# Attention of a two-layer decoder trunk put on one step clock: even projections, value products a step later, a prologue that overlaps the first scores

## The chip, the cores and the metric

The program runs on the eight cores of one Trainium2 chip; each core computes one of the eight sequences of the batch, and the cores exchange nothing. The metric is device time in microseconds of the slowest core. Engines are named as the profile names them: PE (TensorE), DVE (VectorE), ACT (ScalarE), POOL (GpSimd) and SP (SyncE, which only issues DMAs here).

## What is computed

Two layers over 2048 tokens of width 1024. The part of a layer that the change touches, from the reference:

```python
h = rms_norm(x, attn_norm_g[l]); proj = h @ w_in[l]
u_pool, dq, dk, dv, fq, fk, fv, fz, gz = jnp.split(proj, split_idx, axis=-1)
y_pool = pool_mixer(u_pool, pool_w[l], pool_scale[l])        # windows 2, 4, 8, 16
dq, dk = rms_norm(...), rms_norm(...)                        # per head of 64, then partial rotary
lam = exp(sum(lp[0]*lp[1])) - exp(sum(lp[2]*lp[3])) + lam_init
o_diff = diff_attention(q1, q2, k1, k2, dv, lam)             # 4 heads, softmax(s1) - lam*softmax(s2)
o_diff = rms_norm(o_diff, diff_subln_g[l]) * (1.0 - lam_init)
fq, fk = rms_norm(...), rms_norm(...)
logf = log_sigmoid(fz + fox_forget_b[l]); F = cumsum(logf)
o_fox = forgetting_attention(fq, fk, fv, logf)               # 8 heads, logits + F_t - F_s
```

The branches are then gated, merged and projected, and a mixture of experts and a per-layer embedding follow; nothing of that is touched.

## The kernel before

The activations of a core, h transposed, lie in `hT` (8 blocks of 128 channels by 2048 tokens). Attention is done in eight **units**: 0 to 3 are the four heads of differential attention, 4 to 7 are pairs of heads of forgetting attention. A unit is first projected: for each of 16 token tiles eight matmuls of 384 columns give q, k and v (`proj_pe`, a tile in two halves of four matmuls, L657). VectorE copies the tile out of its bank (`raw_dve`, L671 and L673 or L675). Four tiles are a group; its norm goes square (ACT, L682), sum (DVE, L692), root (ACT, L700 and L702), multiply (DVE, L709), gains and rotary (POOL, L719 or L727 to L733), then eight transposes on PE (`qk_pe`, "K", L766) and a copy (`qk_dve`, L771).

Then come the **steps** of a unit, 36 in units 0 to 3 and 40 in units 4 to 7: a step is one pair of a query tile T and a key block. For it PE makes the scores (`score_pe`, L788 and L792, or L799 and L802) into one of two pairs of banks, ACT the exponential (`exp_act`, L815, L817, L822, L824), PE the value products (`value_pe`, L846 or L853) into banks 4 and 5. Query tile T of units 0 to 3 ends at steps 0, 2, 5, 9, 14, 20, 27 and 35, of units 4 to 7 at 3, 11, 23 and 39; then `out_dve` (L871 to L891, or L899 and L903) reads the output banks and frees them, `subnorm_pool` and `subnorm_dve` scale, and four transposes ("Y", `y_pe`, L930) with a copy (L935) put the result into `yT`.

While unit u takes its steps, the tiles of unit u+1 are projected between scores and values. All these side jobs (P a projection tile, K, Y, and U and W, the two products of the pooling branch in units 4 to 7) take turns in two banks, 6 and 7; a job waits until the job two before it has been copied out. What each engine does is written out step by step in `attention_pe`, `attention_act`, `attention_dve` and `attention_pool`; every engine takes its list in order, and an engine that waits holds everything behind it. The lists of before place two halves of a projection in steps 1, 3, 6, 10, 15 and 21 and one in the others until step 25 (until 28 in units 4 to 7), with K eight steps behind the end of a group. The square of a group stands in the step in which its last tile ends.

Ahead of unit 0 stands a **prologue** without scores: all 16 tiles of unit 0, its four norms, lambda (a DMA of diff_lambda that SP issues after the last transpose of the norm, four small DVE operations, an exponential) and the forget sums (two products, a chain of fifteen adds of eight columns on DVE, one more product). POOL also issues the weight loads (`unit_load`, three DMAs of 256 KB; `weights_convert`, the experts' weights to bf16 in DRAM).

Of the kernel before, what the change touches and what calls it, by code (L numbers as in the profile page):

```python
# [7 lines left out]
F32 = mybir.dt.float32  # L8
# [9 lines left out]
NT = 16  # L18
# [40 lines left out]
def emit(nc, NL, layer0, table):  # L59
# [38 lines left out]
    with es:  # L98
# [44 lines left out]
        sel_last = sb("sel_last", [128, 128], F32)  # L143
# [25 lines left out]
        carry = TB1f[:, 128:256].rearrange("p (t c) -> p t c", c=8)  # L169
        lamt = TB1f[:, 256:512]  # L170
# [94 lines left out]
        fz_mm, z_dve, z_act, zsum_mm, G_dve, Gsel_mm = (sig(n) for n in ("fz_mm", "z_dve", "z_act", "zsum_mm", "G_dve", "Gsel_mm"))  # L265
# [23 lines left out]
        START_STEPS = ({1, 3, 6, 10, 15, 21}, {4, 12, 24})  # L289
        HALVES = ([], [])  # L290
        for kd, n in ((0, 26), (1, 29)):
            for i_ in range(n):
                HALVES[kd].extend([i_] * (2 if i_ in START_STEPS[kd] else 1))
        GROUP_END = [[HALVES[kd][8 * g + 7] for g in range(4)] for kd in range(2)]
        K_AT = tuple({GROUP_END[kd][g] + 8: g for g in range(4)} for kd in range(2))
        Y_AT = ({7: 0, 14: 1, 25: 2}, {7: 0, 16: 1, 28: 2})
        POOL_STEP = {n: (4 + n // 4, (5, 14, 26, 33)[n % 4]) for n in range(16)}
        U_AT = {(u, i): divmod(n, 4) for n, (u, i) in POOL_STEP.items()}
        UD_AT = {(u, i + 1): divmod(n, 4) for n, (u, i) in POOL_STEP.items()}
        W_AT = {(u, i + 5): divmod(n, 4) for n, (u, i) in POOL_STEP.items()}  # L300

# [3 lines left out]
        def kind(u):  # L305
            return 0 if u < 4 else 1

        def halves(u, i):
            return [h for h in range(32) if HALVES[kind(u)][h] == i] if u < 7 else []

        def tiles_done(u, i):
            return [h // 2 for h in halves(u, i) if h % 2]

        def groups_done(u, i):
            return [t // 4 for t in tiles_done(u, i) if t % 4 == 3] if i >= 0 else []

        def tile_end(u, i):
# [6 lines left out]
        def bank_jobs():
            jobs = []
            for t in range(NT):
                jobs.append(("P", 0, t))
                if t % 4 == 3 and t > 4:
                    jobs.append(("K", 0, t // 4 - 1))
            jobs.append(("K", 0, 3))  # L330
            for u, i in FLAT:
                if u < 7 and i in K_AT[kind(u)]:
                    jobs.append(("K", u + 1, K_AT[kind(u)][i]))
                if i == 3 and u:
                    jobs.append(("Y", u - 1, 3))
                if i in Y_AT[kind(u)]:
                    jobs.append(("Y", u, Y_AT[kind(u)][i]))
                if (u, i) in W_AT:
                    jobs.append(("W",) + W_AT[u, i])
                if (u, i) in U_AT:  # L340
                    jobs.append(("U",) + U_AT[u, i])
                for h in halves(u, i):
                    if h % 2 == 0:
                        jobs.append(("P", u + 1, h // 2))
            jobs.append(("Y", 7, 3))
            return jobs

        JOBS = bank_jobs()
# [1481 lines left out]
```

## Time and profile before

| | |
|---|---|
| median of 3 runs | 3105.79 us (3101.50 to 3151.06) |
| span of the profiled execution, slowest core | 3093.8 us (cores 3061.8 to 3093.8) |
| busy over the span | PE 82%, PEld 43%, DVE 49%, ACT 39%, POOL 29% |
| chain that ended last | PE 62%, DVE 12%, issue 11%, ACT 6%, DMA 5%, POOL 3% |

The span is that of one profiled execution, from the first to the last instruction of its slowest core; the runs' times are taken without a profile. Busy shares are means over stages that differ: in the product stages behind attention PE is busy almost throughout, in attention four fifths. The chain is followed back from the last instruction, each time to what released it; "issue" is time in which an engine waited for nothing that the profile shows. PEclk is the granted clock of TensorE, 1.00 for 2.4 GHz; at 1.2 GHz a matmul takes twice as long and counts as busy all the time. "Idle before" a row is the time its engine stood still just ahead of it, and the name behind the arrow is what released it last.

### The profile page before, as it was taken

How to read it: one execution, taken by the hardware profiler on the slowest of the kernel's cores; microseconds unless marked ns; L12 is line 12 of the kernel's file. 1: busy time of each engine (PE TensorE's matmuls, PEld its weight loads, DVE VectorE, ACT ScalarE, POOL GpSimd, SP SyncE). 2: the span in 40 equal slices, each digit the busy share in tenths (PEclk: the TensorE clock that was granted, in tenths of full speed). 3: DMA queues.
4: the chain of work that ended last, by engine and by line, in shares of the span. 5: the costliest groups of instructions: out<-in, count | busy, mean ns of one | idle time of the engine just before them, and what ended most of it. 6: DMA issues, size and time to landing. Idle time of an engine off the chain costs nothing.

```text
span 3093.8 us, 52483 instructions; the slowest of 8 cores (3061.8 to 3093.8 us)
## 1 busy us (share of the span) xinstructions
PE 2551.6 (82%) x17861; PEld 1320.7 (43%) x17861; DVE 1514.4 (49%) x2970; ACT 1213.5 (39%) x1705; POOL 899.0 (29%) x1038
## 2 busy tenths in 40 slices
PE   3688888878999679996766888788789995999967
PEld 2355544443444334443333555444434443444433
DVE  3566654443454723333755666544434546233356
ACT  4255555563212422222542555555622124222234
POOL 4243344330111232212433343443311013222131
PEclk9799999989999879998987999999899997999989
DMA  7445444334633175657343333333255332666473
GB/s 151 43 48 65 54 52 56 45 43 67 118 40 36 63 211 198 203 179 177 78 128 52 52 52 52 53 56 61 37 94 86 40 38 89 225 206 202 155 185 127
DMA packets 212351, 302.78 MB, mean 98 GB/s; under 512 B 154992, under 2 KB 163712, under 8 KB 203392
## 3 DMA queue, kind: packets, MB, share of 16 engines
q0 software_dynamic: 179008, 215.53, 37.9%
q1 hardware_dynamic: 33088, 83.90, 7.5%
q8 instruction: 153, 2.51, 0.3%
q14 instruction: 102, 0.84, 0.1%
HBM read 340.57 MB, written 104.96 MB: 144 GB/s over the span
## 4 chain that ended last, share of the span: by engine, by line
PE 62%; DVE 12%; issue 11%; ACT 6%; DMA 5%; POOL 3%; DVEq 1%; ACTq 0%; another core or an unknown queue 0%; POOLq 0%; SPq 0%
PE PSa L1128 9%; PE PSa L657 7%; PE PSa L1449 6%; PE PSa L1471 6%; PE PSa L1454 6%; PE PSa L1133 5%; PE PSa L846 4%; PE PSa L1551 3%; DMA wsl<-w_branch 3%; PE PSa L573 2%; PE PSa L788 2%; PE PSa L1144 2%; PE PSa L799 2%; PE PSa L853 2%; DVE sm L692 1%
## 5 line engine op out<-in xcount | busy, mean ns | idle before, releaser
L657 PE MATMUL PSa<-wsl,hT 128*128 128x384 bf16 x2048 | 434.4, 347 | 39.2 <-DVE x_sb L673 18.6
L1128 PE MATMUL PSa<-hT,wsl 128*128 128x512 bf16 x1536 | 369.1, 384 | 19.6 <-DMA wsl<-w_branch 17.5
L1160 ACT ACTIVATE TB<-PSa 128x512 bf16<-128x512 f32 x192 | 114.7, 597 | 454.0 <-PE PSa L1128 452.3
L657 PEld LDWEIGHTS PSa<-wsl,hT 128*128 128x128 bf16 x2048 | 186.2, 103 | 198.5 <-issue 121.7
L815 ACT ACTIVATE x_sb<-PSa 128x1024 bf16<-128x1024 f32 x224 | 225.6, 1021 | 87.5 <-PE PSa L788 86.8
L846 PE MATMUL PSa<-x_sb 128*128 128x129 bf16 x2176 | 185.9, 232 | 85.5 <-ACT x_sb L815 42.3
L822 ACT ACTIVATE x_sb<-PSa 128x1024 bf16<-128x1024 f32 x224 | 223.3, 1022 | 57.9 <-PE PSa L799 55.1
L1128 PEld LDWEIGHTS PSa<-hT,wsl 128*128 128x128 bf16 x1536 | 150.8, 99 | 206.2 <-issue 29.9
L1496 DVE TENSOR_TENSOR TFa<-TFa,PSa 128x512 f32<-128x512 f32 x112 | 77.0, 688 | 286.3 <-PE PSa L1454 280.7
L846 PEld LDWEIGHTS PSa<-x_sb 128*128 128x128 bf16 x2176 | 149.7, 103 | 146.6 <-issue 128.7
L671 DVE COPY TFa<-PSa 128x256 f32<-128x256 f32 x256 | 107.8, 421 | 193.6 <-PE PSa L657 193.4
L1471 PE MATMUL PSa<-R,yT 128*128 128x512 bf16 x896 | 198.5, 383 | 4.0 <-DVE yT L1499 3.8
L1133 PE MATMUL PSa<-yT,wsl 128*128 128x512 bf16 x768 | 198.1, 380 | 0.0
L853 PE MATMUL PSa<-R,x_sb 128*128 128x65 bf16 x2176 | 127.9, 200 | 66.8 <-ACT x_sb L822 30.9
L1181 DVE TENSOR_TENSOR TB<-TB,PSa 128x512 bf16<-128x512 bf16 x128 | 88.1, 688 | 162.3 <-PE PSa L1133 158.3
L1108 POOL DMA_DIRECT2D wsl<-w_in x48 | 42.5, 886 | 422.8 <-PE PSa L1133 404.3
L853 PEld LDWEIGHTS PSa<-R,x_sb 128*128 128x128 bf16 x2176 | 107.2, 102 | 129.5 <-issue 109.2
L1551 PE MATMUL PSa<-wsl,hT 128*128 128x512 bf16 x512 | 125.4, 389 | 42.9 <-ACT hT L450 42.9
L757 POOL TENSOR_TENSOR R<-x_sb 128x260 bf16<-128x260 f32 (+3 forms) x64 | 137.4, 2167 | 66.7 <-PE PSa L853 66.7
L682 ACT ACTIVATE x_sb<-TFa 128x1024 bf16<-128x1024 f32 x64 | 67.6, 1057 | 226.7 <-DVE x_sb L673 132.6
L719 POOL TENSOR_TENSOR x_sb<-TFa,qkg 128x1024 bf16<-128x1024 f32 x32 | 75.2, 2350 | 251.1 <-DVE TFa L709 225.2
L1482 ACT COPY TFa<-PSa 128x512 f32<-128x512 f32 x56 | 32.8, 586 | 280.4 <-PE PSa L1444 163.5
(264 smaller groups left out, 4534.9 us busy)
## 6 DMA issues: line engine op xcount, KB each, us to landing
wgu_s<-moe_w_gu POOLq DMA_DIRECT2D x16, 2048.0 KB, 19.9
wsl<-w_in POOLq DMA_DIRECT2D x96, 256.0 KB, 5.3
y_s<-PR SPq DMA_DIRECT2D x38, 512.0 KB, 4.5
x_sb<-x SPq DMA_DIRECT2D x8, 2048.0 KB, 11.3
wdn_s<-moe_w_dn POOLq DMA_DIRECT2D x16, 1024.0 KB, 24.3
y_s<-yT SPq DMA_DIRECT2D x18, 512.0 KB
h_s<-yT SPq DMA_DIRECT2D x32, 256.0 KB, 2.4
x_s<-x_sb SPq DMA_DIRECT2D x4, 2048.0 KB, 7.3
```

Source lines behind the costliest of these rows:

```text
L657: ins = e.matmul(bk[:, 0:384], hT[:, k, tsl(t)], wv[:, k, 0:384], start=(k == 0), stop=(k == 7))
L757: ins = e.tensor_tensor(VP[T % 4][:, 0:n], Vf[u % 2][:, 0:n], decay[:, u - 4, 0:n, :, T].unsqueeze(3).to_broadcast([128, n, 2, 65]), ALU.mult)
L815: e.activation(P, PSa[:, b0:b0 + 2, :].rearrange("p b c -> p (b c)"), AF.Exp, scale=0.125).then_inc(*e_act.up(li, u, i))
L822: e.activation(P, PSa[:, b0:b0 + 2, :].rearrange("p b c -> p (b c)"), AF.Exp, scale=0.125).then_inc(*e_act.up(li, u, i))
L846: ins = e.matmul(pb[4 + j][:, a * 129:(a + 1) * 129], P[:, at:at + 128], Vd[u % 2][:, kb, :], start=(kb == 0 and a == 0), stop=(kb == 2 * ...
L853: ins = e.matmul(pb[4 + a][:, j * 65:(j + 1) * 65], P[:, at:at + 128], VP[(2 * T + j // 2) % 4][:, m, a, :], start=(m == 0 and j == 0), st ...
L1128: ins = e.matmul(pb[bg], wv[:, k, :], hT[:, k, qsl(q)], start=(k == 0), stop=(k == 7))
L1133: ins = e.matmul(pb[bb], wv[:, 8 + k, :], yT[:, n * 4 + k, qsl(q)], start=(k == 0), stop=(k == 3))
L1449: ins = e.matmul(pb[2 * fc], wv[:, k, fc * 128:(fc + 1) * 128], hTs[j % 2][:, k, :], start=(k == 0), stop=(k == 7))
L1454: ins = e.matmul(pb[2 * fc + 1], wv[:, k, 256 + fc * 128:256 + (fc + 1) * 128], hTs[j % 2][:, k, :], start=(k == 0), stop=(k == 7))
L1471: ins = e.matmul(pb[4 + ix % 3], ACT4[j % 2][:, c, tt * 128:(tt + 1) * 128], WD[c // 2][:, c % 2, cg * 512:(cg + 1) * 512], start=(c == 0) ...
L1551: ins = e.matmul(pb[ba], hT[:, k, tsl(t)], wv[:, k, :], start=(k == 0), stop=(k == 7))
```

## The change

- **One clock.** A step number n runs from −30 to 303 over all units; each engine's list asks tables by n what stands there.
- **Prologue.** Unit 0's 32 halves are spread from n = −30 to 5, so that 13 of its 16 tiles stand ahead of, and three among, the first steps. A score waits only for the K group that its tile needs (before: for group 3). Lambda is loaded with the other parameters into a buffer of its own and computed at n = −14 to −8. The forget products come at n = 2, and their sums on DVE at n = 3 as four shifted adds of 128 columns, one more add and three copies; the third product is gone.
- **Even projections.** The 32 halves of unit u+1 go evenly over the steps from 6 of unit u to 5 of unit u+1, with two cells in the step two after the end of a query tile (where the next tile's first values stand). In units 4 to 6 the pooling products, now in halves too, three a unit, are mixed in; unit 7 has the other seven.
- **Values.** `value_pe` of step n−1 stands at the end of step n, outputs and all that follows a step later.
- **Norms.** With the last tile of a group ending in step n, the square stands at n+1 (before n), the sum at n+3 (n+2), the root at n+4 (n+3), multiply and gains at n+5 (n+4), K at n+9 (n+8). A pool tile's halo copy stands at n, its copy out at n+1, its sums at n+2.
- **POOL.** The conversion of expert weights goes from step 0 of a unit to step 1, `unit_load` from 0 to 7 (now behind the conversion), the pooling weights from 0 to 22.

Core of the diff (line numbers shift: the L657 of before is L674 after, L766 is L783, L788 is L806, L846 is L864):

```diff
-        START_STEPS = ({1, 3, 6, 10, 15, 21}, {4, 12, 24})
...
-        K_AT = tuple({GROUP_END[kd][g] + 8: g for g in range(4)} for kd in range(2))
-        POOL_STEP = {n: (4 + n // 4, (5, 14, 26, 33)[n % 4]) for n in range(16)}
...
+        def room(n):
+            return 2 if tile_end(n - 2) is not None else 1
+
+        def spread(parts, lo, hi):
+            cells = [n for n in range(lo, hi) for _ in range(room(n))]
+            return [(cells[k * len(cells) // len(parts)], part) for k, part in enumerate(parts)]
+
+        def proj_parts(u):
+            return [("P", u, t, half) for t in range(NT) for half in range(2)]
...
+        def fill_parts():
+            placed = spread(proj_parts(0), -LEAD, START[0] + EDGE)
+            for u in range(7):
+                parts = proj_parts(u + 1)
+                if u >= 4:
+                    for at, two in zip((26, 16, 6), reversed(pool_parts(3 * (u - 4), 3 * (u - 3)))):
+                        parts[at:at] = two
+                placed += spread(parts, START[u] + EDGE, START[u + 1] + EDGE)
+            tail = [part for two in pool_parts(9, 16) for part in two]
+            return placed + spread(tail, START[7] + EDGE, STEPS - 9)
...
+        K_AT = {n + 9: v for n, v in GROUPS_AT.items() if v}
+        W_AT = {n + 5: v for n, v in U_AT.items() if v}
...
+        def step_jobs(n):
+            jobs = [("K", u, g) for u, g in K_AT.get(n, [])]
+            if n in Y_AT:
+                jobs.append(("Y",) + Y_AT[n])
+            if n == FORGET_STEP:
+                jobs.append(("F", 0, 0))
+            jobs += [("W", g, q) for g, q in W_AT.get(n, [])]
+            parts = PARTS.get(n, [])
+            ends = [part for part in parts[0:1] if part[3]]
+            return ends + jobs + parts[len(ends):]
...
         def score_pe(e, li, u, i):
             g = flat_no[(u, i)]
-            if i == 0:
-                e.wait_ge(*k_copy.at(li, u, 3))
+            T, m = (DSTEPS if u < 4 else FSTEPS)[i]
+            if m == 0 and (u >= 4 or T % 2 == 0):
+                e.wait_ge(*k_copy.at(li, u, T if u >= 4 else T // 2))
...
         def attention_pe(e, li):
...
+            for n in SPAN:
+                if n >= -1 and n + 1 < STEPS:
+                    score_pe(e, li, *FLAT[n + 1])
+                for job in step_jobs(n):
...
+                if n >= 1:
+                    value_pe(e, li, *FLAT[n - 1])
...
         def attention_act(e, li):
...
+                for u, g in groups_at(n - 1):
+                    square_act(e, li, u, g)
+                for u, g in groups_at(n - 4):
+                    rstd_act(e, li, u, g)
...
         def attention_dve(e, li):
...
+                if tile_end(n - 2) is not None:
+                    out_dve(e, li, *tile_end(n - 2))
...
+                for u, g in K_AT.get(n, []):
+                    qk_dve(e, li, u, g)
+                if n in Y_AT:
+                    yT_dve(e, li, *Y_AT[n])
+                for u, t in RAW_AT.get(n, []):
+                    raw_dve(e, li, u, t)
+                for u, g in groups_at(n - 3):
+                    sum_dve(e, li, u, g)
+                for u, g in groups_at(n - 5):
+                    norm_qk_dve(e, li, u, g)
```

TensorE in the prologue of layer 0 before, from the first projection to the first score: projections (L657), forget products (L529, L530, L533), K transposes (L766), scores (L788).

```order
L657 MATMUL PSa<-wsl,hT 128x384 x48
L529 MATMUL PSa<-TB,tri_f 128x128
L530 MATMUL PSa<-TB,ones_f 128x128
L657 MATMUL PSa<-wsl,hT 128x384 x16
L766 MATMUL PSa<-ident_b,x_sb 128x128 x8
L657 MATMUL PSa<-wsl,hT 128x384 x32
L766 MATMUL PSa<-ident_b,x_sb 128x128 x8
L657 MATMUL PSa<-wsl,hT 128x384 x16
L533 MATMUL PSa<-Gc,sel_last 128x128
L657 MATMUL PSa<-wsl,hT 128x384 x16
L766 MATMUL PSa<-ident_b,x_sb 128x128 x16
L788 MATMUL PSa<-x_sb 128x256 x2
```

The same place after the change (L674 projections, L783 K transposes, L806 and L810 scores and their mask, L864 values).

```order
L674 MATMUL PSa<-wsl,hT 128x384 x64
L783 MATMUL PSa<-ident_b,x_sb 128x128 x8
L674 MATMUL PSa<-wsl,hT 128x384 x24
L783 MATMUL PSa<-ident_b,x_sb 128x128 x8
L674 MATMUL PSa<-wsl,hT 128x384 x12
L806 MATMUL PSa<-x_sb 128x256 x2
L806 MATMUL PSa<-x_sb 128x128 x2
L810 MATMUL PSa<-negm,ident_b 128x128 x4
L674 MATMUL PSa<-wsl,hT 128x384 x4
L806 MATMUL PSa<-x_sb 128x256 x4
L674 MATMUL PSa<-wsl,hT 128x384 x4
```

Before, 128 matmuls and four K groups stand ahead of the first score; after, 100 matmuls and two K groups, and the forget products are behind it.

ScalarE at the end of a group while unit 1 takes its steps 3 to 9, before: exponentials (L815 full, L817 of a tile's last step), square (L682), root (L700, L702). The group's last tile ends in step 5.

```order
L815 ACTIVATE x_sb<-PSa 128x1024 x2
L817 ACTIVATE x_sb<-PSa 128x2x384
L682 ACTIVATE x_sb<-TFa 128x1024
L815 ACTIVATE x_sb<-PSa 128x1024 x3
L700 ACTIVATE sm<-sm,eps_t 128x16
L702 ACTIVATE sm<-sm 128x16
```

The same engine in steps 10 to 17 of unit 1 after the change (L833 and L835 exponentials, L699 square, L717 and L719 root); the group's last tile ends in step 13.

```order
L833 ACTIVATE x_sb<-PSa 128x1024 x4
L835 ACTIVATE x_sb<-PSa 128x2x384
L699 ACTIVATE x_sb<-TFa 128x1024
L833 ACTIVATE x_sb<-PSa 128x1024 x3
L717 ACTIVATE sm<-sm,eps_t 128x16
L719 ACTIVATE sm<-sm 128x16
```

The square moved from behind the exponential of the step in which its tile ends to behind that of the next step; the root still stands three exponentials behind the square.

VectorE in step 16 of unit 0 after the change: output of tile 4 (L889 to L909), raw copies of a projection tile (L688, L690) and the group's sum (L709), which the root waits for.

```order
L889 RECIPROCAL sm<-PSa 128x4
L893 TENSOR_SCALAR sm<-sm,lam 128x2
L896 TENSOR_TENSOR x_sb<-PSa,sm 128x256
L902 SCALAR_TENSOR_TENSOR x_sb<-PSa,sm,x_sb 128x128 x2
L909 SCALAR_TENSOR_TENSOR x_sb,sm<-x_sb 128x128 x2
L688 COPY TFa<-PSa 128x256
L690 CAST x_sb<-PSa 128x128
L709 TENSOR_REDUCE sm<-x_sb 128x16
```

The output, the copies and the sum fall into one step here; in the same unit before, a transposed output's copy stood between them too.

## Rows read from the trace of the kernel before

**Rows 1.** The page's head.

```profile
span 3093.8 us, 52483 instructions; the slowest of 8 cores (3061.8 to 3093.8 us)
```

**Rows 2.** Windows by stage: start:end, length, busy us of each engine, PEclk, DMA.

```profile
62.50:128.20 65.70, 34.95 (x182) 19.11 (x180) 28.02 (x71) 8.51 (x16) 23.40 (x35) 0.76 0.22 19
128.20:205.80 77.60, 63.81 (x616) 39.16 (x613) 45.89 (x133) 40.81 (x49) 28.93 (x39) 0.89 0.46 51
205.80:425.40 219.60, 183.71 (x1872) 113.46 (x1872) 140.76 (x408) 120.12 (x144) 86.15 (x112) 0.95 0.50 56
425.40:666.50 241.10, 195.91 (x1792) 109.95 (x1789) 111.06 (x244) 133.64 (x181) 88.14 (x50) 0.92 0.51 62
666.50:728.00 61.50, 44.73 (x439) 23.33 (x440) 23.25 (x46) 39.15 (x49) 21.32 (x13) 0.84 0.25 22
850.00:900.00 50.00, 50.00 (x233) 22.70 (x232) 32.08 (x47) 5.38 (x9) 4.01 (x5) 1.00 0.30 38
1599.20:2256.00 656.80, 521.64 (x4886) 304.48 (x4886) 349.59 (x901) 342.30 (x437) 248.71 (x247) 0.90 0.31 51
205.80:266.00 60.20, 50.44 (x520) 31.11 (x519) 40.42 (x123) 31.92 (x39) 21.43 (x31) 1.00 0.57 67
```

**Rows 3.** Timeline of PE, prologue of layer 0: start, us, [idle before <-releaser].

```profile
62.52 4.54 PE L657 MATMUL PSa<-wsl,hT 128*128 128x384 bf16 x16
74.09 8.17 PE L657 MATMUL PSa<-wsl,hT 128*128 128x384 bf16 x32 [7.03 <-DVE x_sb L673]
...
125.12 1.01 PE L766 MATMUL PSa<-ident_b,x_sb 128*128 128x128 bf16 x8 [9.17 <-POOL x_sb L733]
```

**Rows 4.** Timeline of DVE, prologue of layer 0.

```profile
70.07 0.22 DVE L500 TENSOR_TENSOR TB<-TB 128x64 f32<-128x64 f32 x1 [10.30 <-DMA TB<-diff_lambda]
...
79.81 0.28 DVE L673 CAST x_sb<-PSa 128x128 bf16<-128x128 f32 x1
...
85.97 5.77 DVE L553 TENSOR_TENSOR TB<-TB,Gend 128x8 f32<-128x8 f32 x15
```

**Rows 5.** Timeline of POOL, the last of group 0's gains.

```profile
88.29 0.44 POOL L733 TENSOR_TENSOR x_sb<-x_sb 128x128 bf16<-128x128 f32 x1
```

**Rows 6.** Waits of PE, 127 to 731 us: in total, times, longest.

```profile
PE PSa L846 <- ACT x_sb L815: 21.5, 16, 3.0
PE PSa L846 <- DVE x_sb L884: 20.5, 22, 2.0
PE PSa L853 <- ACT x_sb L822: 15.6, 22, 1.4
PE PSa L930 <- ACT PR L592: 12.5, 6, 2.3
```

**Rows 7.** Waits of ACT in the same stretch.

```profile
ACT x_sb L682 <- DVE x_sb L675: 47.9, 16, 5.5
```

**Rows 8.** Timeline of PE, unit 1, at full clock.

```profile
216.32 0.81 PE L657 MATMUL PSa<-wsl,hT 128*128 128x384 bf16 x4
216.97 0.62 PE L846 MATMUL PSa<-x_sb 128*128 128x129 bf16 x8
217.53 0.39 PE L788 MATMUL PSa<-x_sb 64*128 64x256 bf16 x4
217.85 0.82 PE L657 MATMUL PSa<-wsl,hT 128*128 128x384 bf16 x4
```

**Rows 9.** Timeline of DVE, an output of unit 1 and the copy behind it.

```profile
240.12 0.18 DVE L871 RECIPROCAL sm<-PSa 128x4 f32<-128x4 f32 x1 [0.35 <-PE PSa L846]
...
241.13 0.61 DVE L884 SCALAR_TENSOR_TENSOR x_sb<-PSa,sm,x_sb 128x128 f32<-128x128 f32 x2 [0.17 <-DVE x_sb L878]
...
242.35 0.42 DVE L671 COPY TFa<-PSa 128x256 f32<-128x256 f32 x1
```

**Rows 10.** The page's costliest groups: busy, mean ns | idle before.

```profile
L815 ACT ACTIVATE x_sb<-PSa 128x1024 bf16<-128x1024 f32 x224 | 225.6, 1021 | 87.5 <-PE PSa L788 86.8
```

**Rows 11.** The page's DMA issues: KB each, median us to landing.

```profile
wgu_s<-moe_w_gu POOLq DMA_DIRECT2D x16, 2048.0 KB, 19.9
```

More of the change, by code:

```diff
@@ L142, in emit @@
         tri_f = sb("tri_f", [128, 128], F32)
[L143 removed]
+        lamt_sb = sb("lamt", [128, 256], F32)
         mhalf = sb("mhalf", [128, 1], F32)
@@ L303, in nsteps, with tile_end @@
             return 36 if u < 4 else 40
[L305 to L317, printed above, removed]
+        def tile_end(n):
+            if not 0 <= n < STEPS:
+                return None
+            u, i = FLAT[n]
@@ L318, in tile_end @@
             for T, last in (DLAST if u < 4 else FLAST).items():
                 if last == i:
-                    return T
+                    return u, T
             return None
[L324 to L346, printed above, removed]
@@ L348, in emit, with pool_parts @@
-        JOBS = bank_jobs()
+        def room(n):
[5 more added lines that the diff above has]
+            return [("P", u, t, half) for t in range(NT) for half in range(2)]
+        def pool_parts(lo, hi):
+            return [[("U", g, q, half) for half in range(2)] for g, q in POOL_PARTS[lo:hi]]
@@ new lines, in emit, with groups_at @@
+        Y_AT = {START[u] + i: (u, g) for u in UNITS for i, g in (((8, 0), (15, 1), (26, 2)) if u < 4 else ((8, 0), (17, 1), (29, 2)))}
+        Y_AT.update({START[u] + 5: (u - 1, 3) for u in UNITS if u})
+        FORGET_STEP = 2
+        SPAN = range(-LEAD, STEPS)
+        def groups_at(n):
+            return GROUPS_AT.get(n, [])
+        def step_jobs(n):
[8 more added lines that the diff above has]
+            return ends + jobs + parts[len(ends):]
@@ new lines, in attention_dve @@
+            for n in SPAN:
+                if n == -LEAD:
+                    forget_logit_dve(e, li)
+                if tile_end(n - 2) is not None:
+                    out_dve(e, li, *tile_end(n - 2))
+                if n == -14:
+                    lambda_sums_dve(e, li)
+                if n == -8:
+                    lambda_dve(e, li)
+                for u, g in K_AT.get(n, []):
[8 more added lines that the diff above has]
+                    norm_qk_dve(e, li, u, g)
+                if n == FORGET_STEP + 1:
+                    forget_sum_dve(e, li)
+                if n == 13:
+                    decay_of(e, li)
+                for g, q in U_AT.get(n, []):
+                    pool_halo_dve(e, li, g, q)
+                for g, q in U_AT.get(n - 2, []):
+                    pool_u_dve(e, li, g, q)
+                if tile_end(n - 3) is not None and tile_end(n - 3)[0] < 4:
+                    subnorm_dve(e, li, *tile_end(n - 3))
@@ L1048, in attention_pool @@
             e.wait_ge(*rope_pool.at(li, 3))
[L1049 to L1056 removed]
+            for n in SPAN:
+                u, i = FLAT[n] if n >= 0 else (-1, -1)
+                if i == 1:
                     if u < 7:
```

253 lines of the change are left out of this document (99 added, 154 removed).

## Prediction

> **What bounds it now.** I read the page's head first: the profiled core took 3093.8 us [rows 1], 12.0 us under the median of the runs, 3105.79. All sums below are made against 3093.8; at the end 12 is added. Then the windows by stage [rows 2]. The change touches only attention, which runs from the first projection (62.5 us) to the first branch product (728 us) in layer 0 and from 1599.2 to 2256 in layer 1: 65.7 + 599.8 + 656.8 = 1322.3 us, 43% of the span. In layer 0's body TensorE is busy 63.81 + 183.71 + 195.91 + 44.73 = 488.2 of 599.8 us while VectorE, ScalarE and GpSimd are busy about half of it. So TensorE is the engine to fill, and its time splits in three:
>
> - idle: 599.8 − 488.2 = 111.6 us;
> - busy at half rate: the granted clock is 0.89, 0.95, 0.92 and 0.84 in the four stretches [rows 2]. A mean clock c between the two levels 2.4 and 1.2 GHz means that a share 2(1−c) ran at half rate and took twice as long, so busy × (1−c) is excess: 7.0 + 9.2 + 15.7 + 7.2 = 39 us;
> - work at full clock: 488.2 − 39 = 449 us.
>
> In the 65.7 us ahead of it (sixteen projection tiles of unit 0, nothing else) TensorE is busy 34.95 us at clock 0.76, some 27 us of full-clock work.
>
> **The prologue.** The rows of TensorE there show one wait of 7.03 us after two tiles and one of 9.17 before the last transposes [rows 3]. VectorE's rows tell the first: it stood 10.30 us for the DMA of diff_lambda, issued only when the last norm transpose was done, and with it the raw copies that free the two projection banks [rows 4]. The fifteen chained adds of the forget sums take 5.77 us more in the same queue [rows 4]. The second wait is the chain of a group's norm: raw copy (ends 80.09 for tile 3), square, sum, root, multiply on three engines, then GpSimd's gains (end 88.73 [rows 5]): 8.7 us.
>
> After the change lambda's load is out of the way, the forget sums are five to eight wide operations at step 3, and the first score stands behind only 13 tiles and K groups 0 and 1. Working through: start at 62.5. A tile costs 4.54/2 = 2.27 us cold [rows 3] and 1.3 warm (0.65 a half [rows 8]). Four tiles end near 70, the raw copy at 70.6; the norm chain takes 8.7, plus 1.0 because copies of later tiles are queued between, so 80.3; transposes (1.01 cold [rows 3], some 0.6 warm) and copy, 1.3 together, give 81.6. The order has K ahead of tile 7's raw copy on VectorE, and tile 8 waits for that copy: 82.3. Three tiles, partly cold, to 88. Group 1's chain started at 82.3: 92.0, K 0.6, then three halves at 0.9: first score near 95.2, its exponential 1.1 later, at 96.3 instead of 128.2. So the prologue becomes 33 us instead of 65; TensorE still idles some 9 us in it. Six halves (6 × 0.65 = 3.9 us) move into the body.
>
> **The body.** Nothing of TensorE's work goes away: 449 + 4 = 453 us. What changes is the 112 us idle and the 39 us of excess. The wait table of TensorE [rows 6] names them:
>
> 1. Values waiting for an exponential: 21.5 + 15.6 = 37 us. ScalarE's table says why: its square waits 47.9 us for raw copies of units 4 to 7 alone, of the tile that ended in the same step [rows 7], and the next exponential is queued behind it. The change puts the square one step later (about 1.53 us: score 0.32, half a tile 0.65, values 0.56 [rows 8]), and the raw copy is done by then. And the values of step n−1 now stand at step n: exponential k is wanted only at the head of step k+1 (by the score that reuses its bank). Window: two steps less one score, 2.7 us, for 1.02 us of work [rows 10]. But the root on ScalarE still waits for VectorE's sum, and where a tile end falls on that step VectorE has out, raw and sum in a row, as the order shows: 2.23 + 0.55 + 1.2 [rows 9] = 4.0 us, 4.3 from the step's head with the hand-over, root done about 4.9, the exponential behind it at 5.9, wanted at 4.7. That is 1.1 us twice in each of units 0 to 3: 9 us. With 3 for the bursts of the other units I leave 12 of 37.
> 2. Values of a new tile waiting for the output banks (20.5 us [rows 6]). From reciprocal to the end of the last read is 1.62 us [rows 9], plus 0.25 of hand-over. The step now offers score 0.32 and two halves, 1.63. So 0.25 remains where both cells are filled, 0.7 where the plan fills one, and at a unit's start, where tiles 7, 0 and 1 end within three steps and VectorE also has raw and a 1.2 us norm in between, 0.7 + 1.6 + 0.7. Sum for a unit 4.7, for four 19: no gain. The value delay hides nothing here, since both the end of a tile and the start of the next are late by the same step.
> 3. Transposes of K waiting for the gains: nine steps behind the data instead of eight, yet the norm is at five instead of four, so the gap stays four steps, and steps get shorter. I leave 6.
> 4. Y waiting for ScalarE's copy of a pool tile (12.5 us [rows 6]): that copy waited for the halo, which is now one step earlier. Near 0; 2 left.
> 5. Forget sums at VectorE step 3, just ahead of the outputs of tile 1: about 3 us of copies and adds behind raw, 5 us in all for one stall a layer, where the body had none.
> 6. Unit 7 has seven pool tiles where it had four: ScalarE has 40 exponentials there, seven copies and seven scales. Both engines come near 45 us; I take 52 for a unit that took 61.5. Idle 6.
>
> Together 12 + 19 + 6 + 2 + 5 + 6 = 50 us idle instead of 112. The half-rate excess: the first 60.2 us of unit 1 ran at clock 1.00, against 0.95 over units 1 to 3 [rows 2], so its tail (steps 26 to 35, without projections) had what there was. That tail is now filled evenly. I take 15 instead of 39 and keep 5 to 39 as bounds. Body: 453 + 50 + 15 = 518 us, prologue 33, so 551 a layer instead of 665.5 and 656.8 [rows 2].
>
> Costed at nothing: the moves of loads to steps 1, 7 and 22 on GpSimd's queue. A unit's weights leave at step 7 behind a conversion whose larger part lands 19.9 us after issue by the median [rows 11] and are wanted 35 to 39 steps later, over 50 us. If that cover went, each microsecond late would stall all projections. The earlier diff_lambda load hides behind the norms ahead of attention. ScalarE's exponentials stay as many and as long.
>
> The Trainium skill's page "TensorE: Matmul & The Clock Gate" (Part 1) speaks against the change: it says that once three cores of a die run dense matmuls, a current limiter takes the die to 13/16 of the clock. Here the stretch 850 to 900 us is 50.00 of 50.00 us busy on a chip with all eight cores at work, and its granted clock is 1.00 [rows 2]. By the rule, 453 us of work would become 558 a layer; by the row it stays 453, and I take the row.
>
> **Sum.** 1322.3 − 2 × 551 = 220 us less: 3094 − 220 = 2874, with 12 added 2886. I give **2885 us**.
>
> **Rivals.**
>
> - *The waits only move.* The plan is even, but each lateness finds another queue: idle stays 112 and the excess 39. Then only the prologue pays, 2 × (32 − 4) = 56 us: 3050. For it: tile ends did not improve in my own count. Against: squares behind the wrong copy are behind a large part of today's waits for exponentials, and the tail is cold for a reason that is removed. 0.1.
> - *ScalarE becomes the bound in units 4 to 6.* It is busy 133.64 of 241.1 us there [rows 2], 45 a unit; TensorE's work is (195.91 − 15.7)/3 = 60 a unit, 58 with one pool tile fewer. If the bursts (square, root, two pool copies) don't fit, a unit takes 70 instead of about 64: 6 × 6 = 36 us more, 2921. 0.15.
> - *Denser products cost clock.* If the whole body ran at the worst clock that a stretch of it has now, 0.84 [rows 2], the excess would be 453 × 0.16 = 72 us instead of 15: 2 × 57 = 115 us more, 3001. Against it stands the row of 850 to 900, busy throughout at 1.00. 0.03. The page of the Trainium skill named above would make it 105 us a layer and 3096.
> - *Slower than before: weights late.* Place: the first projection of unit u+2, queued since step 7 behind the conversion. The load is issued seven steps (11 us) later than now. It is slower than before only if each of the twelve loads keeps TensorE for over 220/12 = 18 us, that is, lands some 70 us after issue; 20 us for the conversion ahead of it is far from that. 0.03.
>
> **Numbers.** The forecast case (0.69) has its own range: idle 35 and excess 5 give 493 + 31, that is 1048 for two layers and 2832; idle 80 and excess 30 give 563 + 36, 1198 and 2982. The ScalarE case lies inside. Unforeseen bursts are likelier than unforeseen gains, but each of my waits also partly hides another, which pulls the low end to 2815. Range 2815 to 2985; above it lie the other three rivals. What a measurement here can tell from no change is about 2%, 62 us: faster means under 3044. Chances: faster 0.91 (the forecast, ScalarE, and more than half of the first and third rival), within 2% 0.06, slower 0.03.
>
> **What would show it.** (a) From the first projection to the first exponential 33 us in both layers, with two waits of 4 to 5 us for K and no wait for diff_lambda. (b) ScalarE's squares waiting for raw copies of units 4 to 7: from 47.9 us to under 10. (c) TensorE's waits for exponentials near 12 us a body, and those for the output banks still near 20. (d) No cold tail: granted clock 0.97 or more in every unit. (e) Diff units near 65 us, units 4 to 6 near 64, unit 7 near 52. The prediction is wrong if idle in the body stays over 90 us, or if the clock falls though idle falls. The stages outside attention should not change.

## The result, and the profile after

The changed kernel took 2997.74 us (median of 4 runs, 2994.02 to 3007.7), the kernel before 3103.64 beside it (median of 4, 3096.62 to 3151.06). That is 106 us less by the medians; the ratio is 0.9679, 95% interval 0.9652 to 0.9706, which is 100 us of 3104. I had forecast 220; 2998 lies above my range. Some runs took up to 11% longer, with a lower clock on the four cores of one die; the ratios, this one too, and all times from here on leave them out, which leaves two runs of e3 and of e11 and one of e7.

In the profiled execution core 0 was the slowest with 3006.0 us, 88 under the span of before. From the first projection to the first branch product its two layers took 609.5 + 606.8 us, where those of before took 665.5 + 657.5: 107 us less, as by the medians. The rest of the span's difference is the stretch between the two attentions, 888 us on this core against 871 on the profiled core of before; on the other seven cores it takes 858 to 872 us and in the kernel before 859 to 873, so that stage did not change. The windows by stage of core 0, with the columns of [rows 2]; the first two are the prologue and unit 0 of layer 0, then units 1 to 3, 4 to 6 and 7, then prologue and body of layer 1:

```profile
62.50:98.80 36.30, 24.98 (x125) 13.12 (x124) 14.91 (x38) 6.38 (x11) 12.53 (x21) 0.81 0.49 55
98.80:171.10 72.30, 59.73 (x613) 37.19 (x612) 47.81 (x141) 40.34 (x50) 27.47 (x39) 0.95 0.46 49
171.10:392.80 221.70, 184.22 (x1888) 115.52 (x1887) 141.25 (x411) 118.99 (x146) 82.36 (x116) 0.95 0.46 52
392.80:596.00 203.20, 170.49 (x1735) 102.91 (x1751) 112.72 (x223) 130.67 (x173) 92.05 (x55) 0.97 0.67 74
596.00:670.00 74.00, 50.76 (x506) 28.83 (x511) 51.36 (x77) 44.15 (x60) 27.79 (x15) 0.90 0.23 20
1558.00:1595.10 37.10, 24.83 (x131) 13.05 (x128) 15.42 (x40) 6.35 (x12) 14.31 (x24) 0.80 0.51 65
1595.10:2165.00 569.90, 468.08 (x4734) 286.07 (x4756) 353.81 (x852) 333.72 (x427) 229.75 (x225) 0.94 0.34 56
```

The first projection of this run starts at 61.80 us, in layer 1 at 1559.53, so the prologues take 37.0 and 35.6 us from there to the first exponential, where 33 was forecast: this half of the argument held. The body of layer 0 takes 571.2 us instead of my 518. TensorE is busy 465.2 of them, so it idles 106 us, not 50; and busy time by (1 − clock) gives 3.0 + 9.2 + 5.1 + 5.1 = 22 us of excess from half rate, not 15. That leaves 443 us of work at full clock, 10 under my 453. TensorE's waits in that body, which answer to [rows 6] (L864 is now the value product, L674 the projection, L593 the pool product, L902 the read that frees the output banks):

```profile
PE PSa L864 <- DVE x_sb L902: 35.4, 24, 3.8
PE PSa L674 <- DVE x_sb L788: 12.9, 3, 4.7
PE PSa L674 <- DVE x_sb L692: 12.0, 11, 2.1
PE PSa L593 <- ACT PR L604: 9.3, 3, 8.2
PE PSa L806 <- ACT x_sb L833: 6.2, 10, 1.0
```

The waits for exponentials are all but gone. What is left hangs on VectorE: its outputs, its copies and, one engine further (L604 waits for L619), its work on the pool tile. VectorE is busy only about 353 of 571 us. Why it is late is seen where its timeline and GpSimd's are laid side by side. VectorE (start, us, line), an output of unit 1:

```profile
229.83 0.17 DVE L889 RECIPROCAL sm<-PSa 128x4 f32<-128x4 f32 x1
230.11 1.78 DVE L893 TENSOR_SCALAR sm<-sm,lam 128x2 f32<-128x2 f32 x1
231.80 0.41 DVE L896 TENSOR_TENSOR x_sb<-PSa,sm 128x256 f32<-128x256 f32 x1
```

and GpSimd, the gains of a group, at the same time:

```profile
228.68 1.41 POOL L744 TENSOR_TENSOR x_sb<-TFa,x_sb 128x256 f32<-128x256 f32 x2 [7.35 <-DVE TFa L726]
230.04 1.82 POOL L746 TENSOR_TENSOR x_sb<-TFa,qkg 128x768 bf16<-128x768 f32 x1
```

L893 scales two numbers a partition, 0.23 us by the median, and takes 1.78 us here: it ends when L746 does. TensorE stood 1.88 us for this output. The same in unit 7, VectorE's three sums of a pool tile and GpSimd's multiplies for the decay (undisturbed, one of the three sums takes 0.71):

```profile
622.63 9.84 DVE L629 TENSOR_TENSOR PR<-PR 128x527 f32<-128x527 f32 x3
632.64 0.69 DVE L640 SCALAR_TENSOR_TENSOR PR<-PR 128x512 bf16<-128x512 f32 x1 [0.17 <-DVE PR L629]
```

```profile
624.05 7.86 POOL L774 TENSOR_TENSOR R<-x_sb 128x1820 bf16<-128x1820 f32 x2
```

Behind these 9.84 us stood ScalarE's copy of the next pool tile (8.42 us) and TensorE (8.2, the longest wait of its L593 above). The same sums in units 4 to 7 of layer 0, grouped by form (busy, mean ns | idle before), before the change and after it:

```profile
L611 DVE TENSOR_TENSOR PR<-PR 128x527 f32<-128x527 f32 x16 | 11.3, 708 | 46.0 <-ACT PR L592 46.0
L611 DVE TENSOR_TENSOR PR<-PR 128x526 f32<-128x526 f32 x12 | 8.5, 707 | 1.3
```

```profile
L629 DVE TENSOR_TENSOR PR<-PR 128x527 f32<-128x527 f32 x16 | 14.5, 908 | 4.9 <-ACT PR L604 4.9
L629 DVE TENSOR_TENSOR PR<-PR 128x526 f32<-128x526 f32 x12 | 16.1, 1343 | 1.3
L629 DVE TENSOR_TENSOR PR<-PR 128x524 f32<-128x524 f32 x8 | 10.5, 1313 | 0.8
```

In the kernel before, none of the forty sums in layer 0 overlapped with GpSimd's multiplies. The even plan put its pool tiles beside them. I call *excess* what VectorE's operations took above the median of their line while an operation of GpSimd ran beside them, summed from the trace: in units 4 to 7 of layer 0 it was under 4 us before and is some 27 after; in units 0 to 3 it is some 20 us in both kernels.

Unit lengths of layer 1, from a unit's first exponential to the next unit's (unit 7 to 1.0 us behind the start of its last), read from the starts of ScalarE's exponentials:

| kernel | 0 | 1 | 2 | 3 | 4 | 5 | 6 | 7 |
|---|---|---|---|---|---|---|---|---|
| before | 76.7 | 73.2 | 71.6 | 73.2 | 79.2 | 78.2 | 79.4 | 58.4 |
| forecast | 65 | 65 | 65 | 65 | 64 | 64 | 64 | 52 |
| after | 72.4 | 71.7 | 70.2 | 78.5 | 65.4 | 69.7 | 68.0 | 72.2 |
| e1 | 72.5 | 71.8 | 70.2 | 78.5 | 73.1 | 82.9 | 86.1 | 76.0 |
| e2 | 72.7 | 71.8 | 70.2 | 78.5 | 65.4 | 61.8 | 65.7 | 61.9 |
| e3 | 70.6 | 67.2 | 66.4 | 72.7 | 62.1 | 69.3 | 68.0 | 69.1 |
| e5 | 72.6 | 71.8 | 70.2 | 78.5 | 67.6 | 68.7 | 71.0 | 73.2 |
| e6 | 72.5 | 71.8 | 70.2 | 78.5 | 73.6 | 74.2 | 77.6 | 65.9 |
| e10 | 79.5 | 78.4 | 78.9 | 86.1 | 66.7 | 75.0 | 75.7 | 80.4 |
| e13 | 69.7 | 67.3 | 66.4 | 72.6 | 62.1 | 61.9 | 68.5 | 61.3 |

### The profile page after: what moved, and what is told of

It reads as the page before. It is cut to its first block, busy times and chain, and to the rows that moved or that the text cites. A ratio compares the mean times of both kernels' runs of the same rounds, so it can differ in the third digit from the quotient of the medians.

```text
span 3006.0 us, 52290 instructions; the slowest of 8 cores (2967.3 to 3006.0 us)
## 1 busy us (share of the span) xinstructions
PE 2484.1 (83%) x17665; PEld 1310.3 (44%) x17857; DVE 1553.6 (52%) x2952; ACT 1209.7 (40%) x1705; POOL 887.7 (30%) x1037
## 4 chain that ended last, share of the span: by engine, by line
PE 63%; DVE 12%; issue 10%; DMA 7%; ACT 4%; POOL 4%; DVEq 0%; ACTq 0%; POOLq 0%; SPq 0%
PE PSa L1129 10%; PE PSa L674 9%; PE PSa L1450 6%; PE PSa L1472 6%; PE PSa L1455 6%; PE PSa L1134 5%; PE PSa L1552 3%; DMA wsl<-w_branch 3%; PE PSa L864 3%; PE PSa L817 2%; DVE PR L629 2%; PE PSa L806 2%; PE PSa L1145 2%; PE PSa L871 2%; PE PSa L584 1%
## 5 line engine op out<-in xcount | busy, mean ns | idle before, releaser
L674 PE MATMUL PSa<-wsl,hT 128*128 128x384 bf16 x2048 | 434.3, 345 | 65.8 <-DVE x_sb L788 25.9
L833 ACT ACTIVATE x_sb<-PSa 128x1024 bf16<-128x1024 f32 x224 | 221.8, 1020 | 111.8 <-PE PSa L806 111.7
L674 PEld LDWEIGHTS PSa<-wsl,hT 128*128 128x128 bf16 x2048 | 180.7, 101 | 184.5 <-issue 113.8
L864 PE MATMUL PSa<-x_sb 128*128 128x129 bf16 x2176 | 180.4, 227 | 68.7 <-DVE x_sb L902 68.7
L688 DVE COPY TFa<-PSa 128x256 f32<-128x256 f32 x256 | 107.7, 421 | 243.0 <-PE PSa L674 242.9
L864 PEld LDWEIGHTS PSa<-x_sb 128*128 128x128 bf16 x2176 | 146.2, 101 | 119.8 <-issue 101.1
L1472 PEld LDWEIGHTS PSa<-R,yT 128*128 128x128 bf16 x896 | 87.6, 99 | 112.7 <-issue 12.6
L1486 ACT ACTIVATE TFa<-PSa 128x512 f32<-128x512 f32 x112 | 66.9, 597 | 173.6 <-PE PSa L1450 173.5
## 6 DMA issues: line engine op xcount, KB each, us to landing
wdn_s<-moe_w_dn POOLq DMA_DIRECT2D x16, 1024.0 KB, 23.5
```

The lines of the kernel that those rows point to most:

```text
L674: ins = e.matmul(bk[:, 0:384], hT[:, k, tsl(t)], wv[:, k, 0:384], start=(k == 0), stop=(k == 7))
L833: e.activation(P, PSa[:, b0:b0 + 2, :].rearrange("p b c -> p (b c)"), AF.Exp, scale=0.125).then_inc(*e_act.up(li, u, i))
L864: ins = e.matmul(pb[4 + j][:, a * 129:(a + 1) * 129], P[:, at:at + 128], Vd[u % 2][:, kb, :], start=(kb == 0 and a == 0), stop=(kb == 2 * ...
L1472: ins = e.matmul(pb[4 + ix % 3], ACT4[j % 2][:, c, tt * 128:(tt + 1) * 128], WD[c // 2][:, c % 2, cg * 512:(cg + 1) * 512], start=(c == 0) ...
```

## The experiments

Each starts from the changed kernel. Ratios are to the kernel before, run on the same chip; the changed kernel's is 0.968.

**e1, four pool tiles in every late unit.**

```diff
-for at, two in zip((26, 16, 6), reversed(pool_parts(3 * (u - 4), 3 * (u - 3)))):
+for at, two in zip((28, 20, 12, 4), reversed(pool_parts(4 * (u - 4), 4 * (u - 3)))):
...
-            tail = [part for two in pool_parts(9, 16) for part in two]
-            return placed + spread(tail, START[7] + EDGE, STEPS - 9)
+            tail = [part for two in pool_parts(12, 16) for part in two]
+            return placed + spread(tail, START[7] + EDGE, STEPS - 16)
```

> The sixteen tiles of the pooling branch stand four in each of units 4 to 7 again, instead of three, three, three and seven; everything else as in the changed kernel. Theory A (unit 7 is too full: its pool tiles form one serial chain halo, copy, sums, product, and the chain is longer than the steps between them): unit 7 falls from 72.2 us to about 60 (58.5 in the kernel before, with four tiles), units 4 to 6 grow by one tile of TensorE work, 1.9 us each, net 6 us a layer, 12 in all: about 2986. Theory B (each pool tile costs its stall wherever GpSimd multiplies the values for the decay at the same time): the time only moves between the units, unit 7 gives 12 and units 4 to 6 take 12: 2998.

Measured 3080 us, ratio 0.996 (0.9939 to 0.9982): 82 us slower than the changed kernel, which neither theory had. Unit 7 did not fall, units 5 and 6 rose to 83 and 86. The new places hit GpSimd's multiplies still more often; the excess in units 4 to 7 is 49.5 us. One pool tile of unit 6, VectorE and then GpSimd; in the first row one of the two sums alone took 7.98 us:

```profile
559.50 8.79 DVE L629 TENSOR_TENSOR PR<-PR 128x527 f32<-128x527 f32 x2
```

```profile
558.38 8.53 POOL L774 TENSOR_TENSOR R<-x_sb 128x780 bf16<-128x780 f32 x4
```

**e2, light decay multiplies.**

```diff
-ins = e.tensor_tensor(VP[T % 4][:, 0:n], Vf[u % 2][:, 0:n], decay[:, u - 4, 0:n, :, T].unsqueeze(3).to_broadcast([128, n, 2, 65]), ALU.mult)
+lo = 0 if u == 4 else 57
+ins = e.tensor_tensor(VP[T % 4][:, 0:n, :, lo:65], Vf[u % 2][:, 0:n, :, lo:65], decay[:, u - 4, 0:n, :, T].unsqueeze(3).to_broadcast([128, n, 2, 65 - lo]), ALU.mult)
```

> GpSimd multiplies only 8 of the 65 columns of the decayed values in units 5 to 7 (unit 4 in full), so part of the computation is left out and the output is another; waits and signals stay. Theory B (VectorE's pool sums are stretched while GpSimd's large multiply runs, 9.84 us instead of 2.32 and 5.12 instead of about 1.5, and copy, projection and raw copies wait behind them): the sums take 2.4 us or less everywhere, unit 7 falls from 72.2 to about 62, units 5 and 6 from 67.8 to about 64: 18 us a layer, 36 in all, about 2962. Theory A (the chain in unit 7 is what is long): the sums may be quicker, the unit stays near 70: 2990 or more.

Measured 2957, ratio 0.9554 (0.9518 to 0.9589), against 2962 forecast. Unit 7 takes 61.9 us, unit 5 61.8; the excess is 4.9. The clock of unit 7 rose from 0.89 (the first row, after) to 0.97 (e2): part of the half-rate time had come with the stalls.

```profile
596.00:659.00 63.00, 43.28 (x401) 23.84 (x405) 46.88 (x69) 35.69 (x49) 27.04 (x14) 0.89 0.21 15
```

```profile
587.20:640.00 52.80, 40.82 (x401) 23.01 (x405) 36.31 (x70) 35.97 (x50) 14.58 (x14) 0.97 0.23 17
```

**e3, light gains.** The lines show units 1 to 3; in units 4 to 7, 32 of a tile's 256 columns are left.

```diff
...
+w = 48 if u == 0 else 6
-qkg[0][:].rearrange("p (h d) -> p h d", h=4)[:, :, 16:64].unsqueeze(1).to_broadcast([128, 4, 4, 48]), ALU.mult)
+qkg[0][:].rearrange("p (h d) -> p h d", h=4)[:, :, 16:16 + w].unsqueeze(1).to_broadcast([128, 4, 4, w]), ALU.mult)
```

> GpSimd's gain multiplies are cut to an eighth of their columns for units 1 to 7 (the rotated columns of units 1 to 3 stay whole), so part of the computation is left out and the output is another. Theory C (at each unit's start, GpSimd's gains, 4.1 us, stand ahead of the root of tile 0's norm, and VectorE's own norm behind that root; and VectorE is slowed while they run): the three waits of 0.70, 1.67 and 3.29 us for the output banks in the first steps of units 1 to 4 fall to about 0.7, 1.6 and 0.7, and the other waits for the output banks (35.4 us a layer in all) fall to near 20: 15 us a layer, 30 in all, about 2968. Theory D (the waits come from VectorE's own queue of out, raw and norm): at most 5 us a layer, 2988 or more.

Two runs, 2947 and 2955 us: 47 less, more than the 30 of theory C. Units 1 to 3 lose 4 to 6 us each, and the excess in units 0 to 3 falls from some 20 us to 6. This run takes GpSimd's queue and its hold on VectorE away together; e7 looks at the second alone. The queue alone was not measured: a version with the root of the output norm on VectorE (e4) gave no result.

**e5 and e6, pool tiles at other steps.** The insertion places become (24, 20, 14) in e5, and (22, 18, 12, 4) in e6, where the tail of unit 7 has four tiles at steps of its own.

> The pool tiles stay three in each of units 4 to 6 and seven in unit 7, but those of units 4 to 6 stand where GpSimd has no decay multiply: their sums on VectorE come at steps 24, 32 and 39 of a unit instead of 15, 28 and 1. Nothing else is changed. Theory B (a VectorE operation that reads and writes SBUF alone stands still while GpSimd's multiplies run, and the pool tile's copy, the projection banks and the output banks wait behind it): units 5 and 6 lose the stalls of 6 to 7 us at step 5 and 3.7 at step 14, about 5 us each, and unit 7 the one at its step 5, about 4: 14 us a layer, about 2970. Theory A (only the seven tiles of unit 7 cost): 2992 or more.

> Four pool tiles in each of units 4 to 7, as in e1, but with their sums at steps 13, 23, 31 and 37 (in unit 7 at 12, 23, 28, 33), between GpSimd's decay multiplies. Theory B: e1 was slow only because its tiles hit the multiplies; the excess of VectorE's operations beside GpSimd's, 27.4 us in units 4 to 7 of the changed kernel and 49.5 in e1, falls under 8 as in e2 (4.9), units 4 to 6 take 63 to 66 us, unit 7 about 60: near e2, 2960. Rival: four tiles a unit are too many for these units' chains wherever they stand: units 5 and 6 stay above 72 us as in e1, 3040 or more.

e5: 3012, ratio 0.9732 (0.9714 to 0.975), a miss: 14 us slower than the changed kernel, not 28 faster. The stalls that it aimed at went (layer 1): step 5 of unit 5 from 6.4 us to 1.6, step 14 from 3.9 to 2.5. But step 2 rose from 1.7 to 4.1, since the sums of step 39 now ran into the multiplies of step 1 (one L629 of 4.02 us), and steps 23 to 30, where the tiles now stand, took 17.8 instead of 12.9. The excess halved, 27.9 to 12.7 in layer 1, and the time did not follow. So a place free of multiplies is not all that a pool tile needs; what else steps 23 to 30 lacked I did not settle. e6: 3034, ratio 0.979 (0.9769 to 0.9811): 46 us better than e1 with as many tiles a unit, 74 worse than I had said. Its sums of step 13 reached VectorE late enough to meet the multiplies of step 14: a stall of 8 to 13 us at step 14 or 15 of each unit, excess 24.1.

**e7, no SBUF-only operation ahead of the release of the banks.** Shown without the semaphores and without the computation of 1/lambda (`lam4[:, 6:7]`).

```diff
-e.reciprocal(rl, O[:, :, :, 128])
-e.tensor_scalar(rl[:, :, 1], rl[:, :, 1], lam4[:, 5:6], None, ALU.mult)
+e.tensor_scalar(O[:, :, 1, 128], O[:, :, 1, 128], lam4[:, 6:7], None, ALU.mult)
+e.reciprocal(rl, O[:, :, :, 128])
```

> In the output of units 0 to 3 the small scaling by lambda (two numbers a partition, SBUF to SBUF) that stands between the reciprocal and the release of the output banks is replaced by a scaling of the two sums in PSUM by 1/lambda, ahead of the reciprocal; same results to rounding, as many operations. Theory B (only operations that touch SBUF alone stand still beside GpSimd): the four times in a layer where this operation of 0.06 us took 0.4 to 2.0 us (6.7 us in all) disappear, and with them as much of TensorE's 35.4 us of waiting for the output banks: 6 us a layer, about 2985. Rival (VectorE is slowed whatever it reads, or the wait is bound by something else): 2995 to 3000.

One run, 2989.8, so the time is weak evidence. The trace is better. The small scaling (its undisturbed time is 0.23 us, not the 0.06 that I wrote), by form in the changed kernel and in e7, layer 0:

```profile
L893 DVE TENSOR_SCALAR sm<-sm,lam 128x2 f32<-128x2 f32 x32 | 16.0, 500 | 3.9 <-DVE sm L889 0.6
```

```profile
L893 DVE TENSOR_SCALAR PSa<-PSa,lam 128x2 f32<-128x2 f32 x32 | 7.2, 224 | 12.7 <-PE PSa L866 12.7
```

Of e7's 64 in both layers 28 ran for at least half of their time beside an operation of GpSimd, and none took over 0.23 us: what the operation touches decides. Units 0 to 3 of layer 1 take 71.3, 70.8, 69.7 and 75.8 us, 5.2 together under the changed kernel's.

**e8 and e10, the value products in their own step.** e8 moves the products alone, e10 also VectorE's output and the output norm.

```diff
-                if n >= 1:
-                    value_pe(e, li, *FLAT[n - 1])
+                if n >= 0:
+                    value_pe(e, li, *FLAT[n])
```

In e10 further, and the same for both parts of the output norm:

```diff
-                if tile_end(n - 2) is not None:
-                    out_dve(e, li, *tile_end(n - 2))
+                if tile_end(n - 1) is not None and tile_end(n - 1) != (7, 3):
+                    out_dve(e, li, *tile_end(n - 1))
```

> The value products stand in their own step again, behind its jobs, instead of a step later; the rest of the change stays. My step 1 said that waits for exponentials fall from 37 to 12 us a layer by the square's delay and this one together. If the value delay carries most of it: waits for exponentials back to 30 or more, 20 us a layer, about 3040. If the delayed square alone did it: waits stay near 12 and the time within 10 us of 2998.

> The value products in their own step, and VectorE's output and both parts of the output norm one step earlier too, so that the distance from the products to the output is as in the changed kernel (in e8 it was a step longer). My prediction's account: the delay bears only on waits for exponentials, 25 us a layer at most, and not on those for the output banks, since the end of a tile and the start of the next move together: banks near 35 us, about 3030 to 3045. Rival (e8's 80 us of bank waits in units 0 to 3 come from the missing delay itself): 3150 or more.

e8: 3189, ratio 1.0317 (1.0289 to 1.0344). e10: 3101, ratio 1.0018 (0.9997 to 1.0039). Waits of TensorE in layer 0, e8 and then e10:

```profile
PE PSa L864 <- DVE x_sb L902: 80.2, 30, 6.3
```

```profile
PE PSa L864 <- DVE x_sb L902: 52.2, 28, 4.3
PE PSa L593 <- DVE x_sb L692: 30.2, 6, 9.7
```

The body of layer 0 in e10, and its longest row of waits for an exponential:

```profile
98.30:739.00 640.70, 506.68 (x4760) 297.48 (x4757) 364.95 (x853) 337.10 (x427) 229.96 (x225) 0.87 0.44 50
```

```profile
PE PSa L871 <- ACT x_sb L842: 4.6, 5, 1.2
```

e8 is no clean undoing: the output stays two steps behind, and the banks come free a step too late. e10 comes close to one, and it overturns my first step. Without the value delay the rest of the change gains nothing, so the delay carries about 100 us, some 50 a layer and twice the 25 that I had allowed it and the square together. And they are not waits for exponentials: these come to 11 us in the body, as in the changed kernel. What rose is TensorE's idle time, 134 us against 106, in waits for the output banks (52.2 against 35.4), where I had written that the delay hides nothing, and of pool products for a raw copy (30.2, where the changed kernel has no such row); and its busy time, 507 us against 465, at a clock of 0.87 against 0.95. Part of it may be the pool tiles again: the excess in units 4 to 7 is 38 us against 27. How the shares depend on each other was not separated.

**e9, the decay multiplies on VectorE; e11, the sum of squares on ScalarE; e12, both with e7's edit.** First e9, then e11; only the core of each.

```diff
-                    decay_v_pool(e, li, u, 1)
...
+        DECAY_AT = {1: 2, 2: 3, 6: 4, 8: 5, 14: 6, 17: 7, 26: 0, 27: 1}
...
+                    decay_v_dve(e, li, u + (i > 25), DECAY_AT[i])
```

```diff
-                    ins = e.scalar_tensor_tensor(DA[:, j], DD[T % 2][:, j], 1.0, DD[T % 2][:, j], ALU.mult, ALU.mult, accum_out=ss[:, j:j + 1])
+                ins = e.activation(junk[2 * (T % 2) + j], DD[T % 2][:, j], AF.Square, accum_out=ss[:, j:j + 1])
```

> The decay multiplies of units 4 to 7 are done by VectorE, one tile at a time, at steps 1, 2, 6, 8, 14, 17, 26 and 27 of a unit, instead of by GpSimd two at a time. Nothing else moves; the plan of TensorE stays. Theory B (the lost time of the late units is VectorE standing still beside GpSimd's multiplies): the excess of 27.4 us falls under 6, units 5 and 6 take 62 to 65 us and unit 7 62 to 66; VectorE does about 10 us more a unit, mostly in its idle time. Between the changed kernel and e2 (2961): about 2968. Rival (these multiplies cost VectorE as much as they disturbed it, since raw copies and outputs queue behind them): 2995 or more.

> The sum of squares of the output norm (units 0 to 3) moves from VectorE to ScalarE, three steps behind the tile's end; the root on GpSimd and the last multiply on VectorE come a step later. Same values. Theory B: the 14 operations that stood beside GpSimd's gains (9 us of excess a layer) leave VectorE's queue, the next tile's output and the raw copies come earlier, and TensorE's 35.4 us of bank waits fall by 6 to 10: 4 to 8 us a layer, about 2986. Rival: two more operations in ScalarE's queue make exponentials late by more than that: 2998 or more.

> The edits of e7, e9 and e11 together. If the three remove different stalls: 12, 30 and 12 us off 2998, about 2945. If they are one stall seen three times: not under 2965.

e9: 2986, ratio 0.9629 (0.9596 to 0.9661). The excess is 2.3 us as theory B had it, yet only 12 of the 30 us came, and the interval touches the changed kernel's (0.9652 to 0.9706): VectorE does the multiplies itself, 2316 ns for the largest, and copies and pool sums queue behind them. e11: 2995 and 2999 us, nothing gained, though the bank waits fell from 35.4 to 31.1. e12: 2977, ratio 0.9594 (0.9559 to 0.9628), the fastest version with the right output, 0.9% under the changed kernel, but well short of 2945. Its excess in layer 0 is 3 us in units 0 to 3 and under 2 in units 4 to 7, hardly anything: to end VectorE's standing still is not enough where the work is only moved.

**e13, both light.**

> The cuts of e2 and e3 together: GpSimd multiplies 8 of 65 columns for the decay in units 5 to 7, and an eighth of the gains' columns in units 1 to 7, so the output is another. e2 took 37 us off, e3 43 to 51 by its two undisturbed runs. Theory: GpSimd's multiplies, by making VectorE stand still and by what queues behind both, are most of the 113 us by which the change fell short of my forecast; the two sets are in different places and add up: 2998 - 37 - 47 = about 2914, units 1 and 2 at 66 us, unit 5 at 61, unit 7 at 60. Rival: both cuts relieve the same queue, or shortfall sits in ScalarE's or TensorE's own pace (half-rate clock): 2935 or more.

Measured 2917, ratio 0.942 (0.9393 to 0.9448), 3 us from the sum. The granted clock is 0.97 or more through the body of layer 0 (units 0 to 3, 4 to 6, 7), and the bank waits are 23.5 us:

```profile
99.90:378.80 278.90, 238.31 (x2500) 149.04 (x2498) 175.54 (x552) 159.29 (x196) 88.89 (x155) 0.97 0.54 56
378.80:570.40 191.60, 171.46 (x1753) 102.25 (x1751) 100.47 (x223) 130.57 (x174) 41.29 (x55) 0.98 0.68 78
570.40:630.70 60.30, 49.32 (x509) 27.70 (x507) 38.14 (x75) 44.20 (x60) 10.14 (x15) 0.97 0.25 22
```

```profile
PE PSa L866 <- DVE x_sb L904: 23.5, 24, 3.8
```

So GpSimd's multiplies, with what they hold up on VectorE and in GpSimd's own queue, account for 81 of the 113 us by which I missed. How these 81 divide between the two is not shown: e12 has as little excess as e13 and takes 60 us more, but there the work is moved, not left out.

## Why the prediction was right and wrong

- **Prologue (a): right.** 37.0 and 35.6 us for 33 (my own sum, 96.3 − 62.5, was 33.8). No wait for diff_lambda; TensorE's two waits for group norms take 9.8 us together, where I said 4 to 5 each.
- **Exponentials, body term 1: size right, account wrong.** 6 us by the largest row and 11 in all, against 12. The start was misread: I summed 37 us from two rows of [rows 6], and a third row of that table, L853 waiting for L824, has 9.9 us more. ScalarE's squares still wait 52 us for raw copies (33.2 and 18.9; I had said under 10 for units 4 to 7, it is 18.9), and it costs TensorE little. I had put that partly on the value delay; but e10, without it, has the same 18.9 and the same 11 us of waits for exponentials. I gave the square and the delay 25 us a layer together and the delay no effect on the banks; e10 shows some 50 a layer, in other waits and in half-rate time.
- **Output banks, term 2: the step that failed in units 0 to 3.** I took 1.62 us from reciprocal to release from [rows 9], one undisturbed output, and 19 us in all; it measured 35.4, where before had 20.5. At unit 1's start I had 0.7 + 1.6 + 0.7 and the trace has 0.70, 1.67 and 3.29: GpSimd does a group's gains (4.1 us) ahead of the root of tile 0's norm, and VectorE's last multiply stands behind that root. With the gains light (e13) the banks cost 23.5.
- **K, term 3, and Y, term 4: small, as said.** K waits 1.4 us for GpSimd's gains, against 6; Y 1.5 us for VectorE's outputs, against 2. The forget sums (term 5) show 0.3 us in a row of their own, against 5.
- **Pool tiles, term 6 and the other units' bursts in term 1: the step that failed most.** Projections and pool products wait 45 us in all for VectorE's copies and ScalarE's pool copy (L674, L584 and L593), where I had left about 9 for unit 7 and the bursts. I counted seven tiles in unit 7 by their busy time and took 52 us; it took 72.2. I never laid the tiles' new steps against GpSimd's decay multiplies, which the change leaves at steps 1, 6, 14 and 26. e2 gives back 10 us there and 8 in unit 5. Even so, unit 7 stays 10 us above my count.
- **Clock (d): half wrong.** 0.95, 0.95, 0.97 and 0.90 instead of 0.97 or more. The filled tail was not enough while stalls remained; with them gone (e13) it is 0.97, 0.98 and 0.97 in layer 0 and 0.97 in layer 1 with no other cure.
- **Units 4 to 6 (e): nearly right,** 65 to 70 for 64. ScalarE did not become the bound: in e13 units 4 and 5 of layer 1 take 62 us with all their exponentials. Weights late: no row of it.
- **Rivals.** Idle of 106 us is over the 90 that I had named as the sign of being wrong, and close to the 112 of the rival to which I gave 0.1, that each lateness finds another queue. In that it was nearer than my forecast; in the clock it was not, since the excess fell from 39 to 22 us. The third rival's 3001 us agrees with 2998 by chance: it wanted a clock of 0.84 throughout, and the body had 0.95.
- **Open:** of the last 32 us (2917 against 2885) most is unit 7, 61.3 us in e13 against 52, and unit 3, 72.6 against 65. What holds them there was not tried.

The rule in the Trainium skill, page "SBUF — State Buffer", section "Who interferes with whom", fits these rows: it says that VectorE's second SBUF port pair is GpSimd's only one, that an operation of VectorE with two SBUF inputs, or a copy or scalar operation in a two-port mode, takes it under an exclusive lock, and that one with at most one SBUF input otherwise does not. The trace agrees: L629 and L909 (both inputs in SBUF), L893 and L619 (SBUF to SBUF) are held, up to 9.84 us for a row of three; L688 (PSUM to SBUF) took at most 0.43 us in 40 overlaps of at least half its time in the body of layer 0, L902 (one input in PSUM) 0.35 in 17.

## What to carry to other kernels

When a plan moves work, list for each moved piece what runs beside it at its new place on the engine that can hold it, not only what stands in its own queue; a busy share of half says nothing about that. Here no piece of work grew, and operations of 0.7 us took up to 4.4, in e1 up to 8. And take out the parts of a change one by one: the one-step delay of the value products, to which I had given the smaller part, turned out to carry as much time as the whole change gained.

## What was not expected of the hardware

One VectorE sum started 1.1 us into a row of four GpSimd multiplies and took 7.98 us: it got no turn between them (each 1.5 to 2.8 us) and ended 0.6 us after the last. Whether shorter operations with gaps between them would let it in was not tried. And the same multiply of 128 by 2080 took 3.7 to 4.2 us on GpSimd and 2.3 on VectorE, so giving it to GpSimd to spare VectorE bought nothing here: e9, which takes it back, is 12 us faster if anything.
